# The linear-attention scan of a diffusion block, ordered by pairs of chunks instead of one by one

## What was changed

The loop over 16 chunks becomes a loop over eight pairs. `scores` loses its mask, which is a step `mask` of its own. In one pair: a filler call and the norm's sum of the first head, a filler call and that of the second, the scores of the next two chunks, the state products of these two, their value products, then the masks of the next two. In a bank the flag `start` is now set only for the even chunk of a pair and `stop` only for its odd chunk. The norm's first half comes after the last pair of a block; its second half is split by head. For the second pair of heads the filler rate goes from 1.3 to 1.0 a chunk.

```diff
--- before.py
+++ after.py
@@ -1084,8 +1084,6 @@
             return bf(O_AT + (c % 2) * KB, 512)
 
         def core(p, rates, keep=8):
-            deferred = []
-
             def scores(c):
                 blk, cc = c // 4, c % 4
                 o = (c % 2) * 256
@@ -1095,6 +1093,9 @@
                         mm(ps[:, b, o + dr * 128:o + (dr + 1) * 128], kview(p, dr, blk)[hh * 64:(hh + 1) * 64, cc * 128:(cc + 1) * 128],
                            qview(p, dr, blk)[hh * 64:(hh + 1) * 64, cc * 128:(cc + 1) * 128], True, True,
                            [t_k[p][blk], t_q[p][blk]], [t_ps[b]])
+
+            def mask(c):
+                o = (c % 2) * 256
                 tt("dve", atv(c).rearrange("p (h f) -> p h f", f=256), ps[:, 4:6, o:o + 256],
                    maskFB[:].rearrange("p (o f) -> p o f", o=1).to_broadcast([128, 2, 256]), ALU.mult,
                    [t_ps[4], t_ps[5], t_mask], [t_at[c % 2]])
@@ -1104,7 +1105,7 @@
                 for dr in range(2):
                     for hh in range(2):
                         mm(ps[:, 6 + hh, cc * 128:(cc + 1) * 128], xpv(dr, c)[hh * 64:(hh + 1) * 64, :],
-                           qview(p, dr, blk)[hh * 64:(hh + 1) * 64, cc * 128:(cc + 1) * 128], dr == 0, False,
+                           qview(p, dr, blk)[hh * 64:(hh + 1) * 64, cc * 128:(cc + 1) * 128], dr == 0 and c % 2 == 0, False,
                            [t_xp[(dr, c)], t_q[p][blk]], [t_ps[6 + hh]])
 
             def pv_local(c):
@@ -1113,7 +1114,7 @@
                     vv = vview(c)[:, (2 * p + hh) * 128:(2 * p + hh + 1) * 128]
                     for dr in range(2):
                         mm(ps[:, 6 + hh, cc * 128:(cc + 1) * 128], vv, atv(c)[:, hh * 256 + dr * 128:hh * 256 + (dr + 1) * 128],
-                           False, dr == 1, [t_vt[c], t_at[c % 2]], [t_ps[6 + hh]])
+                           False, dr == 1 and c % 2 == 1, [t_vt[c], t_at[c % 2]], [t_ps[6 + hh]])
 
             def onorm_a(blk):
                 st = []
@@ -1129,40 +1130,43 @@
                     st.append((o, t_o, s, t_s))
                 return blk, st
 
-            def onorm_b(blk, st):
-                bs = []
+            def onorm_b(blk, st, hh):
+                b = rbank()
+                mm(ps[:, b, :], onesB[:], st[hh][2], True, True, [t_ones, st[hh][3]], [t_ps[b]])
+                r = f32(O_RS + hh * 2 * KB, 512)
+                t_r = P.alloc("rs%d" % hh, O_RS + hh * 2 * KB, 2 * KB)
+                act(r, ps[:, b, :], AF.Ln, [t_ps[b]], [t_r], scale=1.0 / 128, bias=EPS)
+                act(r, r, AF.Exp, [t_r], [t_r], scale=-0.5)
+                hg = p * 2 + hh
+                t_s = t_sg[(hg, blk)]
+                tt("dve" if p == 1 and blk == 3 else "pool", sgv(hg, blk), st[hh][0], r, ALU.mult, [st[hh][1], t_r], [t_s])
+                t_mix[(hg, blk)] = t_s
+
+
+            for c in range(2):
+                scores(c)
+            for c in range(2):
+                mask(c)
+            held = None
+            for c in range(0, 16, 2):
                 for hh in range(2):
-                    b = rbank()
-                    bs.append(b)
-                    mm(ps[:, b, :], onesB[:], st[hh][2], True, True, [t_ones, st[hh][3]], [t_ps[b]])
-                rs = []
-                for hh in range(2):
-                    r = f32(O_RS + hh * 2 * KB, 512)
-                    t_r = P.alloc("rs%d" % hh, O_RS + hh * 2 * KB, 2 * KB)
-                    act(r, ps[:, bs[hh], :], AF.Ln, [t_ps[bs[hh]]], [t_r], scale=1.0 / 128, bias=EPS)
-                    act(r, r, AF.Exp, [t_r], [t_r], scale=-0.5)
-                    rs.append((r, t_r))
-                for hh in range(2):
-                    o, t_o = st[hh][0], st[hh][1]
-                    r, t_r = rs[hh]
-                    hg = p * 2 + hh
-                    t_s = t_sg[(hg, blk)]
-                    tt("dve" if p == 1 and blk == 3 else "pool", sgv(hg, blk), o, r, ALU.mult, [t_o, t_r], [t_s])
-                    t_mix[(hg, blk)] = t_s
-
-            scores(0)
-            for c in range(16):
-                filler(rates[c // 4], keep if c < 13 else min(keep, 5))
-                while deferred and deferred[0][0] <= c:
-                    onorm_b(*deferred.pop(0)[1])
-
-                if c + 1 < 16:
-                    scores(c + 1)
+                    filler(rates[c // 4], keep if c < 14 else min(keep, 5))
+                    if held:
+                        onorm_b(*held, hh)
+                held = None
+                if c < 14:
+                    scores(c + 2)
+                    scores(c + 3)
                 pv_state(c)
+                pv_state(c + 1)
                 pv_local(c)
-                if c % 4 == 3:
-                    deferred.append((c + 1, onorm_a(c // 4)))
-            return deferred, onorm_b
+                pv_local(c + 1)
+                if c < 14:
+                    mask(c + 2)
+                    mask(c + 3)
+                if c % 4 == 2:
+                    held = onorm_a(c // 4)
+            return held, onorm_b
 
         filler(2.0)
         for kt in late_kt:
@@ -1172,18 +1176,17 @@
         for i in range(8):
             load_cv(i)
         dfr, ob = core(0, [1.25, 1.25, 1.25, 1.25])
-        chain_first = []
         filler(1.0)
-        for _, a in dfr:
-            ob(*a)
+        for hh in range(2):
+            ob(*dfr, hh)
         chain(1, 1.0)
-        dfr, ob = core(1, [1.3, 1.3, 1.3, 1.3])
+        dfr, ob = core(1, [1.0, 1.0, 1.0, 1.0])
         assert len(fill) <= 8, len(fill)
         while len(fill) > 4:
             fill.pop(0)()
             unit_done()
-        for _, a in dfr:
-            ob(*a)
+        for hh in range(2):
+            ob(*dfr, hh)
         while fill:
             fill.pop(0)()
             unit_done()
```

## What the kernel has to compute

```python
def mixer(h, w_in, w_decay, b_decay, gla_norm, conv_w, w_out, s0_f, s0_b, rows):
    proj = h @ w_in
    q, k, v, g, lr_f, lr_b, cb, cc, ch = jnp.split(proj, SPLIT_IDX, axis=-1)
    ...
    o_f, s_f = gla_chunked(qh, kh, vh, la_f, s0_f)           # 4 heads, key 64, value 128
    o_b, s_b = gla_chunked(fl(qh), fl(kh), fl(vh), fl(la_b), s0_b)
    o = o_f + fl(o_b)
    o = o * lax.rsqrt(jnp.mean(o * o, axis=-1, keepdims=True) + EPS)
    o = o * gla_norm
    o_gla = o * jax.nn.silu(g)
    u = cc * ch
    cu = conv3_centred(u, conv_w)
    o_conv = cb * cu
    return jnp.concatenate([o_gla, o_conv], axis=-1) @ w_out, s_f, s_b

def gla_chunked(q, k, v, log_a, s0):      # one chunk, as it is read here
    o_inter = (qc * exp(cum)) @ s
    scores  = (qc * exp(cum)) @ (kc * exp(-cum)).T, masked to the past
    o       = o_inter + scores @ vc
    ...

def block(x, ...):                        # feed-forward 1, mixer, feed-forward 2
    x = x + 0.5 * m(2) * swiglu(h, w1_ffn1, w3_ffn1, w2_ffn1)
    mix, s_f, s_b = mixer(h, ...)
    x = x + m(5) * mix
    x = x + 0.5 * m(8) * swiglu(h, w1_ffn2, w3_ffn2, w2_ffn2)
```

## Baseline

| | |
|---|---|
| median of 3 runs | 1294.38 us (lowest 1294.25) |
| profiled execution, its own time | 1300.03 us |
| its span, slowest core (core 3) | 1298.4 us, cores 1283.1 to 1298.4 |
| mean granted TensorE clock, core 3 | 0.976 (cores 0.976 to 0.991) |
| TensorE busy | 1243.0 us, 96% |
| VectorE, ScalarE, GpSimd busy | 45%, 30%, 13% |
| chain that ended last | TensorE 84%, transfers 6%, VectorE 4% |
| 64x128 matmuls (half height) | 256, 14.0 us |
| 128x128 matmuls of the value products | 128, 12.7 us |
| masks | 32, 0.68 us each, from 620 to 753 us |

### One profiled run, no edit

One profiled execution on the slowest core, in us unless ns is written; L12 is line 12 of the kernel. 1 busy time (PEld: TensorE's weight loads), 2 busy tenths in 40 slices (PEclk: granted clock), 3 DMA queues, 4 the chain that ended last, 5 costly groups with the idle time before them and its releaser, 6 DMA issues.

```text
span 1298.4 us, 18536 instructions; the slowest of 8 cores (1283.1 to 1298.4 us)
## 1 busy us (share of the span) xinstructions
PE 1243.0 (96%) x6276; PEld 564.6 (43%) x6276; DVE 578.6 (45%) x916; ACT 388.9 (30%) x638; POOL 173.6 (13%) x282
## 2 busy tenths in 40 slices
PE   3899999999999999999999999999999999999996
PEld 1344444444344444444444444444444444444444
DVE  3223247344563344766577766311243112432456
ACT  5244100111001244677544445411100111001353
POOL 4012000100001000422434313300001000000000
PEclk8889999999999999999999998899999999999999
DMA  9993724856627110010414225504303121020113
GB/s 212 168 223 65 114 81 146 163 134 177 176 84 123 55 61 23 1 33 26 74 26 102 54 82 98 97 1 78 53 1 66 33 33 33 1 50 1 66 66 130
DMA packets 38684, 104.13 MB, mean 80 GB/s; under 512 B 4416, under 2 KB 11072, under 8 KB 36416
## 3 DMA queue, kind: packets, MB, share of 16 engines
q0 software_dynamic: 19008, 53.72, 24.2%
q1 hardware_dynamic: 19584, 49.23, 11.6%
HBM read 137.76 MB, written 14.68 MB: 117 GB/s over the span
## 4 chain that ended last, share of the span: by engine, by line
PE 84%; DMA 6%; DVE 4%; issue 2%; ACT 2%; POOL 1%; DVEq 0%; ACTq 0%; POOLq 0%; SPq 0%
PE ps L240 84%; DMA sb_arena<-w_ada 3%; DMA sb_arena<-w_adaT 3%; DVE sb_arena L268 2%; ACT sb_arena L253 2%; DVE sb_arena L257 1%; DVE sb_arena L612 1%; POOL sb_arena L237 1%; ACT L253 0%; PE ps L244 0%; POOL sb_arena L257 0%; DVEq L141 0%; POOL sb_arena L262 0%; POOL sb_arena L264 0%; ACTq L141 0%
## 5 line engine op out<-in xcount | busy, mean ns | idle before, releaser
L240 PE MATMUL ps<-sb_arena 128*128 128x512 bf16 (+5 forms) x5840 | 1194.3, 368 | 27.8 <-DVE sb_arena L257 9.2
L240 PEld LDWEIGHTS ps<-sb_arena 128*128 128x128 bf16 (+3 forms) x5840 | 537.6, 99 | 678.2 <-issue 113.3
L253 ACT ACTIVATE sb_arena<-ps 128x512 f32<-128x512 f32 (+3 forms) x281 | 166.3, 599 | 694.5 <-PE ps L240 653.6
L257 DVE TENSOR_TENSOR sb_arena<-sb_arena,ps 128x512 bf16<-128x512 f32 (+1 forms) x208 | 142.8, 687 | 422.1 <-PE ps L240 373.3
L268 DVE SCALAR_TENSOR_TENSOR sb_arena<-ps,sb_der,sb_arena 128x512 f32<-128x512 f32 (+1 forms) x200 | 145.2, 728 | 127.3 <-PE ps L240 127.3
L253 ACT ACTIVATE sb_arena<-sb_arena 128x512 bf16<-128x512 f32 (+3 forms) x194 | 124.1, 662 | 83.6 <-DVE sb_arena L268 69.3
L237 POOL DMA_DIRECT2D sb_arena<-w_ffn x88 | 47.0, 545 | 602.1 <-PE ps L240 518.9
L264 POOL TENSOR_SCALAR sb_arena<-sb_arena,sb_der,sb_modT 128x512 bf16<-128x512 f32 x48 | 46.5, 970 | 251.2 <-DVE sb_arena L257 172.0
L257 DVE TENSOR_TENSOR sb_arena<-sb_arena 128x512 f32<-128x512 f32 (+1 forms) x98 | 63.9, 694 | 33.8 <-ACT sb_arena L253 33.2
L612 DVE SCALAR_TENSOR_TENSOR sb_arena<-sb_arena 128x1024 f32<-128x1024 f32 x48 | 58.5, 1219 | 27.3 <-DMA sb_arena<-w_adaT 27.3
L268 DVE SCALAR_TENSOR_TENSOR sb_arena<-sb_arena,sb_vec 128x512 f32<-128x512 f32 (+1 forms) x72 | 54.8, 780 | 13.0 <-POOL sb_arena L262 7.8
(11 more groups left out here) (46 smaller groups left out, 153.9 us busy)
## 6 DMA issues: line engine op xcount, KB each, us to landing
sb_arena<-w_adaT SPq DMA_DIRECT2D x48, 512.0 KB, 3.6
sb_arena<-w_ffn POOLq DMA_DIRECT2D x44, 512.0 KB, 8.2
sb_arena<-w_ffn POOLq DMA_DIRECT2D x44, 256.0 KB, 9.6
sb_arena<-w_ada POOLq DMA_DIRECT2D x12, 512.0 KB, 31.8
y<-sb_arena SPq DMA_DIRECT2D x24, 256.0 KB, 2.2
sb_arena<-x POOLq DMA_DIRECT2D x4, 1024.0 KB, 10.9
sb_arena<-x SPq DMA_DIRECT2D x4, 1024.0 KB, 16.8
xspill<-sb_arena SPq DMA_DIRECT2D x4, 1024.0 KB, 3.9
```

The lines of the kernel that those rows point to most:

```text
L240: return P.add("pe", lambda e: e.matmul(out, lhsT, rhs, start=start, stop=stop), reads=flat(reads), writes=flat(writes))
L253: return P.add("act", lambda e: e.activation(out=out, in_=in_, func=func, **kw), reads=flat(reads), writes=flat(writes))
L257: return P.add(eng, lambda e: e.tensor_tensor(out=out, in0=in0, in1=in1, op=op), reads=flat(reads), writes=flat(writes))
```

## On the chip

The edit saved 0.55% of the run time.

| | before | changed |
|---|---|---|
| ratio of the times, first comparison | 1 | 0.9945 [0.9925, 0.9965] |
| ratio, taken again on another occasion | 1 | 0.9939 [0.9914, 0.9965] |
| median of all times taken with the second ratio | 1293.8 us | 1287.46 us |
| span of the profiled execution, slowest core | 1298.4 us | 1285.9 us |
| TensorE busy, same core | 1243.0 us (6276 matmul records) | 1220.0 us (6156, 120 are missing) |

The kernel is faster by 0.55%, 7.1 us of 1294.3 (4.5 to 9.7 us by the interval). In three of the six runs of the first comparison, the profiled one among them, one die of the changed kernel ran at a lower clock for a long time, so the ratios leave such runs out (they are not the quotients of the medians) and the profile shown is the second one taken.

The account below looks back on a forecast made before the run. It took TensorE as the limit from about 618 to 755 us, busy 110.1 of 117 us, then 16.6 of 20. Sum: 1294.4 - 3.5 - 1.5 - 1.2 + 1.0 = 1289 us, range 1281 to 1297.

Parts of the forecast that it names:

- 1.5 us ahead of that: Earlier window of the scan: 1.5 us won back of TensorE's 6.9 us idle time there.
- lumps on VectorE: Two masks of 0.69 us, then two norm products before the next state products may write; 1 us charged.
- a mask would have two fillers to hide behind: At the rate of 1.0, a pair's mask has two fillers as cover; counted within the 3.5 us.
- idle terms: TensorE idle time won back: 3.5 us in the scan's last stretch and 1.5 us of the 6.9 before.
- The clock: After 755 us, granted clock 0.87; a denser stretch ahead may bring that on sooner; nothing charged.
- Fillers running out: Last stretch: rate 1.3 spends fillers by the twelfth chunk; rate 1.0 gives all chunks one; 3.5 us back.
- The norm sums apart: Last stretch: each norm sum follows a filler of its own; counted within the 3.5 us.
- Grouping the small matmuls: Fewer changes between half-height and full-height matmuls; 0.04 us a chunk, 1.2 us saved over 32 chunks.
- The way to a slower kernel: Lumps: 1 us wait in each of 16 pairs; clock low longer; gains lost plus 4 us, 1298 us.

## Afterwards

### Why the prediction was right in its sum and wrong in its reasons

The prediction was 1289 us, 5.2 us less than before by its terms, range 1281 to 1297. It won back 3.5 us of idle time where it took the fillers to run out and 1.5 us ahead of that, 1.2 us by grouping, and lost 1.0 us to lumps on VectorE. Measured were 7.1 us less, ratio 0.9945 [0.9925, 0.9965], and when the two were compared again 0.9939. Sign, size and range hold. That the sum came this close is in part luck: in the scan (the stretch from the last block transpose to the last norm sum) alone 9.7 us went away at a full clock, most of it by something that had no amount of its own in the sum.

**The main cause** is the rhythm of the pairs: two filler calls in a row, then two chunks, with both masks behind them. Alone, with matmuls still chunk by chunk, the norm's sums together and the filler rate at 1.3, it took the scan from 155.3 to 148.2 us on cores that kept their full clock, 7.1 of the 9.7 us (the medians over all cores, 156.8 and 149.7 us, give 7.1 us as well), and the whole time to a ratio of 0.9943 [0.9916, 0.9970], as far as the whole change. TensorE's waits fell from 9.7 to 4.4 us on a core. The prediction saw that a mask would have two fillers to hide behind, but gave this no amount beside the rate and the sums, and charged 1 us for lumps on VectorE; its idle terms less that charge are 4.0 us, too little. Two masks together do take 1.3 us, but they come when the next chunks' value products are two fillers, some 3.5 us, away, and the state products behind a block no longer follow on one filler.

**The clock** was put at nothing, with the thought that a denser scan might bring on the lower clock sooner. In the scan it went the other way. In the kernel before, six of eight cores had stretches there with a granted clock of 0.50 (1.2 instead of 2.4 GHz), each within 1.0 us behind a wait of TensorE, and one took up to 1.6 us; core 1 needed 12.35 us for 76 matmuls that took core 3 10.77 us. The changed kernel, whose waits in the scan are 1.1 to 1.5 us, had none. This is what makes 11.2 us of 9.7 us between the medians.

**Fillers running out** at the end of the second scan was to be the main gain: 3.5 us, by the rate of 1.0 with sums and masks better covered. That was too much for the rate. With the rate alone changed the scan took 154.9 instead of 156.8 us by the medians, 1.9 us less, and about 2.0 us less if the half clock that stood on all eight cores is taken off; the whole time stayed at a ratio of 1.0011 [0.9996, 1.0026], and why the 2 us don't arrive there stays open. With the old rate in the changed kernel the scan took 146.9 instead of 145.6 us. Much of the idle time at the end isn't there because fillers are short: with the rate lowered a wait of 1.7 us for VectorE stood again near the end.

**The norm sums apart** were part of the same term. In the kernel before, putting them apart left 156.0 us and a ratio of 0.9992, nothing that the time shows. In the changed kernel, putting them together cost 3.7 us (149.3 against 145.6 us), 2.1 us of it in waits and 1.6 us in half clock behind a wait of 2.8 us. The parts don't add. Reckoned in one order at a full clock, the rhythm takes 7.1 us, sums apart and the rate of 1.0 together nothing more (148.2 us with and without), grouping 2.6 us (148.2 to 145.6); by the medians the middle step is 1.6 us, which is one stretch at half clock.

**Grouping the small matmuls** was put at 1.2 us (0.04 us in each of 32 chunks, 1.28 us), by the argument that twelve small matmuls take 0.65 us, 54 ns each, so that little is lost. The step that failed is that average, and the term was sized at half of what it measured. The eight half-height ones (64 rows) run in twos, one two each 56 ns, 0.22 us in all, and the four full-height value products take 0.22 us; the other 0.2 us is a change to half height (95 ns) and one back (96 ns), with some 20 ns besides. Sixteen such round trips less were worth 2.6 us: with the matmuls chunk by chunk again the scan took 148.2 instead of 145.6 us, and with 66 round trips instead of 18 it took 153.6 us, 0.17 us for each. The Trainium skill, in TensorEngine Tiling (Array Packing), Key Properties, says that changing the tiling mode drains TensorE, while changing only the tile doesn't; the trace agrees, with 95 and 96 ns.

**The way to a slower kernel**, 1 us more of waiting in each of 16 pairs and a clock kept down, didn't come. Recorded waits are 5.3 us in four places, and the granted clock just behind the scan, 0.87 to 0.99 over the cores before, was 0.96 to 1.00. Its price was not worked out from its terms either: 16 us more of waits would make some 1304 us, not 1298.

**What stays open.** The scan lost 9.7 us at a full clock and 11.2 us by the medians, and the whole time 7.1 and 7.9 us by the two ratios. The intervals reach to 9.7 and 11.1 us, so it may be that all of it arrives, and no run settles it. What the half clock costs in each kernel comes from one execution of each. A wait doesn't always bring it on: cores 3 and 7 of the kernel before had the same waits as core 1 and kept their clock. Why the rhythm removes just these waits is read from where they stood, and no run took one of its two halves (fillers in twos, masks behind both chunks) alone. The theory that two sums in a row use up two of the four ring banks between fillers fits the waits of 2.8 us, but the bank itself was not changed in any run.

### What to carry to other kernels

Count the changes between half-height and full-height matmuls in a tight loop, and multiply by what the trace shows for one (here 0.19 us a round trip in gaps, 0.16 to 0.17 us at the end); an average over the small matmuls hides it. Before comparing cores or kernels, look at the granted clock of each core in the stretch: here 1.6 us of half clock looked like an effect of the order. When independent work fills the gaps of a dependent chain, deal it out in pieces long enough to cover the whole answer of the other engines (here two units, 3.5 us, and two chunks), before asking how evenly it lies. And try a cause alone in both directions: in the new order sums apart were worth 2.1 us at a full clock and 3.7 us with the clock, in the old order nothing that the time shows.

### What the runs showed of the hardware

Two half-height matmuls on different halves of the rows start 3 to 4 ns apart and share their time, so four of them cost what two full ones do, and a change of height costs about 95 ns each way.

In the nine profiles, one of each kernel, stretches with a granted clock of 0.50 lay in the scan on 38 cores (of 72), and each began inside a wait of TensorE or at most 2.0 us behind the end of one; 512-column matmuls start 427 ns apart in them instead of 216 ns. The waits alone don't decide it: of the eight cores of the kernel before, all with waits of 1.7 and 2.6 us, two kept a clock of 1.00 throughout the scan, and no core of the changed kernel lost it.

VectorE's convolution taps, whose inputs both lie in SBUF, were stretched when a GpSimd product ran beside them. Timeline of core 3, kernel before:

```profile
660.45 3.99 DVE L268 SCALAR_TENSOR_TENSOR sb_arena<-sb_arena,sb_vec 128x512 f32<-128x512 f32 x2
660.50 2.53 POOL L257 TENSOR_TENSOR sb_arena<-sb_arena 128x512 bf16<-128x512 f32 x2
```

and in the kernel with the rhythm alone, where GpSimd starts as the taps end:

```profile
645.63 1.60 DVE L268 SCALAR_TENSOR_TENSOR sb_arena<-sb_arena,sb_vec 128x512 f32<-128x512 f32 x2
647.19 2.49 POOL L257 TENSOR_TENSOR sb_arena<-sb_arena 128x512 bf16<-128x512 f32 x2 [3.66 <-ACT sb_arena L253]
```

The two taps take 1.60 us alone and 3.99 us beside the product, 2.4 us more, close to its 2.53 us, and the longest wait of TensorE in the kernel before, 2.61 us at 665.38, stands right behind. That the stretched taps cause it is not shown: in the kernel with the rhythm alone TensorE waits 2.60 us right behind the taps that took 1.60 us. The Trainium skill, in SBUF — State Buffer, Terms, says that VectorE and GpSimd take a shared pair of ports in turn, the loser standing still for a whole instruction; these rows agree in the sum, and don't tell which engine held the ports first. In the stretch all taps take 30.7 us in the kernel before, 27.3 us with the rhythm alone and 29.5 us in the changed kernel, so the effect differs with the order, and no run took it alone.
